# Column tiles for the short token tile, a pooling input in two halves, and head scores issued in pairs

## The edit

Products of tile 4 with 512 columns are cut into four of 128 columns; quarter i is written to partitions 32i to 32i+31 of the bank, and its readers take four blocks. The pooling input is made in two halves of 272 tokens for each of the four groups of channels. The scores of heads 2i and 2i+1 of the two mechanisms with eight heads are issued one right after the other, in the step of the even head; they contract over rows 0 to 63 and 64 to 127 of TensorE. VectorE still reads the odd head's scores one step later. For the differential heads both banks are now claimed before the first of the two scores is issued.

```diff
+HALF = NTOK // 2
...
+def tail_blocks(c, n):
+
+    return [(slice(DEC * (i // P), DEC * (i // P) + DEC), slice(i, i + P)) for i in range(c, c + n, P)]
...
+def scores_at(mech, g):
+
+    t, hd = divmod(g, HEADS[mech])
+    if mech == "diff":
+        return [(t, hd, 0), (t, hd, 1)]
+    return [(t, hd, 0), (t, hd + 1, 0)] if hd % 2 == 0 else []
...
 (order in which banks are filled)
-            plan += [(("u", f), "act") for f in range(4)]
-            plan += [((x,), "act") for x in ("us", "hist", "pool_p", "pool_s")]
+            plan += [(("u", f, i), "act") for f in range(4) for i in range(2)]
+            plan += [((x,), "act") for x in ("hist", "pool_p", "pool_s")]
...
-                plan += [((mech, "s", *divmod(g, HEADS[mech]), c), "dve")
-                         for c in range(2 if mech == "diff" else 1)]
+                plan += [((mech, "s", t, hd, c), "dve") for t, hd, c in scores_at(mech, g)]
...
 (TensorE, projections)
                 for k in range(KC):
-                    last = nc.tensor.matmul(b[0:ROWS[t], 0:n], xT[:, k, tok(t)], w[:, k, 0:n],
-                                            start=(k == 0), stop=(k == KC - 1))
+                    if t == NT - 1 and n == 512:
+                        for part, cols in tail_blocks(0, n):
+                            last = nc.tensor.matmul(b[part, 0:P], xT[:, k, tok(t)], w[:, k, cols],
+                                                    start=(k == 0), stop=(k == KC - 1))
+                    else:
+                        last = nc.tensor.matmul(b[0:ROWS[t], 0:n], xT[:, k, tok(t)], w[:, k, 0:n],
+                                                start=(k == 0), stop=(k == KC - 1))
...
 (TensorE, pooling input)
-                    b = fill(("u", f))
-                    if f == 0:
-                        xT_ready(0, NT - 1)
-                    for k in range(KC):
-                        last = nc.tensor.matmul(b[:, :], weights(S_U)[:, k, P * f:P * f + P], xT[:, k, 0:SEQ],
-                                                start=(k == 0), stop=(k == KC - 1))
-                    last.then_inc(bank_filled, 1)
-                b = fill(("us",))
-                for f in range(4):
-                    for k in range(KC):
-                        last = nc.tensor.matmul(b[:, DEC * f:DEC * f + DEC],
-                                                weights(S_U)[:, k, P * f:P * f + P], xT[:, k, SEQ:NTOK],
-                                                start=(k == 0), stop=(k == KC - 1))
-                last.then_inc(bank_filled, 1)
+                    for i in range(2):
+                        b = fill(("u", f, i))
+                        xT_ready(0, 2 if i == 0 else NT - 1)
+                        for k in range(KC):
+                            last = nc.tensor.matmul(b[:, 0:HALF], weights(S_U)[:, k, P * f:P * f + P],
+                                                    xT[:, k, HALF * i:HALF * i + HALF],
+                                                    start=(k == 0), stop=(k == KC - 1))
+                        last.then_inc(bank_filled, 1)
...
 (TensorE, scores)
-                    for c in range(2 if mech == "diff" else 1):
-                        b = fill((mech, "s", t, hd, c))
+                    both = [(hd, c, fill((mech, "s", t, hd, c))) for t, hd, c in scores_at(mech, g)]
+                    for hd, c, b in both:
...
 (TensorE, output products)
-                    w = weights(slots[k // 4], 4)
-                    last = nc.tensor.matmul(b[0:ROWS[t], :], mixT[:, k, tok(t)],
-                                            w[:, k % 4, 512 * j:512 * j + 512],
-                                            start=(k == 0), stop=(k == KC - 1))
+                    w = weights(slots[k // 4], 4)[:, k % 4, 512 * j:512 * j + 512]
+                    if t == NT - 1:
+                        for part, cols in tail_blocks(0, 512):
+                            last = nc.tensor.matmul(b[part, 0:P], mixT[:, k, tok(t)], w[:, cols],
+                                                    start=(k == 0), stop=(k == KC - 1))
+                    else:
+                        last = nc.tensor.matmul(b[0:ROWS[t], :], mixT[:, k, tok(t)], w,
+                                                start=(k == 0), stop=(k == KC - 1))
...
 (ScalarE, readers; those of VectorE change in the same way)
+            def rows_copied(dst, b, t):
+
+                if t < NT - 1:
+                    return nc.scalar.copy(dst, b)
+                for part, cols in tail_blocks(0, 512):
+                    last = nc.scalar.copy(dst[:, cols], b[part, 0:P])
+                return last
```

More of the change, by code:

```diff
@@ L74, with scores_of_step @@
 LAG = {"dsa": 2, "sb": 3, "diff": 2}
+def scores_at(mech, g):
[3 more added lines that the diff above has]
+    return [(t, hd, 0), (t, hd + 1, 0)] if hd % 2 == 0 else []
+def scores_of_step(mech, g):
+    t, hd = divmod(g, HEADS[mech])
+    return [(t, hd, c) for c in range(2 if mech == "diff" else 1)]
 def schedule():
@@ L198, in schedule, with bank_plan @@
     return placed
-def bank_plan(steps):
+def bank_plan(steps, scores_at):
     plan = []
@@ L243, in stream_kernel @@
     steps = schedule()
-    plan = bank_plan(steps)
+    plan = bank_plan(steps, scores_at)
     NB = 6
@@ L248, in stream_kernel @@
     rank, last_rank = {}, {"act": 0, "dve": 0}
-    for key, who in plan:
+    for key, who in bank_plan(steps, scores_of_step):
         last_rank[who] += 1
@@ L578, in w_out_load @@
                       .then_inc(slot_in[slots[j]], 16)
-            w_out_load(w_out_even, OUT_EVEN, (lambda: sp.wait_ge(bank_filled, number[("us",)] + 1),
+            w_out_load(w_out_even, OUT_EVEN, (lambda: sp.wait_ge(bank_filled, number[("u", 3, 1)] + 1),
                                               lambda: None))
@@ L796, in step_u @@
                     b = fill(key)
-                    taken(pe, ("us",))
+                    taken(pe, ("u", 3, 1))
                     for f in range(4):
@@ L1151, in step_P @@
                     act.wait_ge(out_rows, 16 * (2 * NT + t))
-                    read(nc.scalar.copy(rows[0:r, 0:512], b[0:r, :]))
+                    read(rows_copied(rows[0:r, 0:512], b, t))
                 elif item == "v":
@@ L1163, in step_P @@
                         act.wait_ge(out_filled, head_no("sb", 3 if t < 4 else 4, 7) + 1)
-                    read(nc.scalar.copy(vodd[0:r, own_block(t), :], b[0:r, :]))
+                    read(rows_copied(vodd[0:r, own_block(t), :], b, t))
                 elif item == "kT":
@@ L1311, in step_u @@
                 for f in range(4):
[L1312 to L1315, removed]
+                    b = filled(act, ("u", f, 0))
+                    read(nc.scalar.copy(uT[:, f, HIST:HIST + HALF], b[:, 0:HALF]))
+                    b = filled(act, ("u", f, 1))
+                    nc.scalar.copy(uT[:, f, HIST + HALF:HIST + SEQ], b[:, 0:SEQ - HALF])
+                    read(nc.scalar.copy(uT[:, f, USAM:UEXT], b[:, SEQ - HALF:HALF]))
                 b = filled(act, ("hist",))
@@ L1422, in rope_products, with rope_block @@
                 r = ROWS[t]
+                if t == NT - 1 and n >= P:
+                    for part, cols in tail_blocks(c, n):
+                        last = rope_block(bank_ap[part, 0:P], t, P, at_ + cols.start - c)
+                    return last
+                return rope_block(bank_ap[0:r, c:c + n], t, n, at_)
+            def rope_block(src, t, n, at_):
+                r = ROWS[t]
                 hd = n // HD
-                x4 = bank_ap[0:r, c:c + n].rearrange("p (h s e) -> p h s e", s=2, e=32)
+                x4 = src.rearrange("p (h s e) -> p h s e", s=2, e=32)
                 for table, dst in ((cos, ropeA), (sin, ropeB)):
@@ L1448, in step_P @@
                     rope_products(b, t, 256, 256, 128)
-                    read(nc.vector.tensor_copy(vdsa[0:r, own_block(t), :], b[0:r, 128:256]), key)
+                    v = b[tail_blocks(P, P)[0][0], 0:P] if t == NT - 1 else b[0:r, 128:256]
+                    read(nc.vector.tensor_copy(vdsa[0:r, own_block(t), :], v), key)
                 elif item == "ki":
@@ L1460, in step_P @@
                         dve.wait_ge(out_rows, 16 * 2 * NT)
-                    read(nc.vector.tensor_copy(rows[0:r, 512:1024], b[0:r, :]), key)
+                    if t == NT - 1:
+                        for part, cols in tail_blocks(0, 512):
+                            last = nc.vector.tensor_copy(rows[0:r, 512:1024][:, cols], b[part, 0:P])
+                        read(last, key)
+                    else:
+                        read(nc.vector.tensor_copy(rows[0:r, 512:1024], b[0:r, :]), key)
                 elif item == "q" or (item == "k" and mech == "diff"):
@@ L1623, in step_y @@
                 hh = h[0:ROWS[t], t, 512 * j:512 * j + 512]
-                read(tt(hh, b[0:ROWS[t], :], hh, ALU.add), key)
+                if t == NT - 1:
+                    for part, cols in tail_blocks(0, 512):
```

(4 more changed lines are left out.)

## What the kernel has to compute

```python
# even layer
u, q, k, v, qi, ki, wi = split(rmsnorm(h) @ w_in)
a_out = pool_mix(concat(pool_hist, u)) * pool_scale      # windowed means, four groups of 128 channels
b_out = dsa_attend(rope(q), rope(qi), wi, rope(k), v, rope(ki))   # 8 heads, keys chosen by top-k of an index score
h += concat(a_out, b_out) @ w_out
# odd layer
sq, sk, sv, dq, dk, dv = split(rmsnorm(h) @ w_in)
c_out = sb_attend(sq, sk, sv)                            # stick-breaking, 8 heads
d_out = diff_attend(rope(dq), rope(dk), dv)              # differential, 4 heads with two score maps each
h += concat(c_out, d_out) @ w_out
# every layer
h += hier_moe(rmsnorm(h))                                # 16 experts, each token goes to two
# end
y = rmsnorm(h)
```

## Where the time went without the edit

| | before |
|---|---|
| median time | 1511.06 us |
| profiled execution, its own time | 1508.31 us |
| its span | 1506.5 us |
| TensorE (PE) busy | 1349.0 us, 90% |
| weight loads (PEld) busy | 921.2 us, 61% |
| VectorE (DVE) busy | 466.6 us, 31% |
| ScalarE (ACT) busy | 281.8 us, 19% |
| GpSimd (POOL) busy | 165.7 us, 11% |
| share of PE in the chain that ended last | 79% |
| mean granted clock of TensorE | 0.915 |

### Its profile

How to read it: one execution, slowest core, us unless ns; L and a number is a source line. 1 busy time by engine, 2 the same in 40 slices (tenths; PEclk the granted TensorE clock), 3 DMA queues, 4 the chain that set the end, 5 groups by cost and what they waited for, 6 DMA issues and landing times.

```text
span 1506.5 us, 31470 instructions
## 1 busy us (share of the span) xinstructions
PE 1349.0 (90%) x13871; PEld 921.2 (61%) x13871; DVE 466.6 (31%) x1125; ACT 281.8 (19%) x694; POOL 165.7 (11%) x216
## 2 busy tenths in 40 slices
PE   6999999996999999948999998989997899999970
PEld 3655445546888898924444454434554789988860
DVE  3047883223001000025345552234544101000006
ACT  2012332210000000012344431122311000000013
POOL 0033210001000000020111221110000100000004
PEclk9898889895999999978999998999987899999995
DMA  9300100008999999872000401011004999999944
GB/s 281 120 9 5 61 2 1 28 32 294 354 400 405 394 399 395 337 281 98 21 15 8 171 15 42 21 65 58 28 15 186 318 393 405 400 395 396 390 135 163
DMA packets 72920, 283.80 MB, mean 188 GB/s; under 512 B 19694, under 2 KB 23838, under 8 KB 64587
## 3 DMA queue, kind: packets, MB, share of 16 engines
q1 hardware_dynamic: 56190, 237.94, 41.2%
q0 software_dynamic: 9216, 31.11, 5.9%
q10 hardware_dynamic: 7372, 12.65, 2.4%
HBM read 257.20 MB, written 24.48 MB: 187 GB/s over the span
## 4 chain that ended last, share of the span: by engine, by line
PE 79%; DVE 8%; issue 7%; DMA 3%; POOL 2%; ACT 1%; ACTq 0%; POOLq 0%; SPq 0%; DVEq 0%
PE bank L1004 23%; PE bank L762 17%; PE bank L933 10%; PE bank L1018 6%; PE bank L1022 5%; PE bank L858 3%; PE bank L889 3%; PE bank L990 2%; PE bank L779 2%; PE bank L867 2%; DVE h L1781 1%; PE bank L942 1%; POOL slot L1920 1%; PE bank L769 1%; DVE xT L1418 1%
## 5 line engine op out<-in xcount | busy, mean ns | idle before, releaser
L1004 PE MATMUL bank<-arena,slot 128*64 128x96 f32 x8192 | 354.5, 248 | 9.7 <-issue 9.5
L1004 PEld LDWEIGHTS bank<-arena,slot 128*64 128x64 f32 x8192 | 344.8, 138 | 17.3 <-issue 14.1
L762 PE MATMUL bank<-slot,xT 128*128 128x512 f32 (+1 forms) x640 | 300.4, 626 | 0.9 <-issue 0.9
L762 PEld LDWEIGHTS bank<-slot,xT 128*128 128x128 f32 (+1 forms) x640 | 114.9, 184 | 160.5 <-issue 159.2
L1018 PE MATMUL bank<-slot,arena 128*32 128x384 f32 x1536 | 174.1, 488 | 2.2 <-ACT arena L1292 2.0
L1022 PE MATMUL bank<-slot,arena 128*32 128x128 f32 (+1 forms) x1024 | 174.0, 327 | 0.2 <-issue 0.2
L933 PE MATMUL bank<-slot,normed 128*128 128x512 f32 (+1 forms) x320 | 150.1, 626 | 0.9 <-ACT normed L1254 0.5
L1765 DVE TENSOR_TENSOR arena<-arena,bank 128x384 f32<-128x384 f32 x32 | 17.7, 554 | 358.6 <-ACT arena L1284 358.6
L1022 PEld LDWEIGHTS bank<-slot,arena 128*32 128x32 f32 x1024 | 108.9, 110 | 20.6 <-issue 1.9
L933 PEld LDWEIGHTS bank<-slot,normed 128*128 128x128 f32 (+1 forms) x320 | 57.9, 186 | 79.8 <-issue 78.7
L858 PE MATMUL bank<-arena 64*128 64x128 f32 (+4 forms) x240 | 85.6, 499 | 3.3 <-DVE stats L1529 1.6
(11 more groups left out here) (171 smaller groups left out, 1163.0 us busy)
## 6 DMA issues: line engine op xcount, KB each, us to landing
slot<-in_moe_w SPq DMA_DIRECT2D x96, 2048.0 KB, 17.5
slot<-in_w_in_odd SPq DMA_DIRECT2D x6, 2048.0 KB, 11.0
expert_rows<-arena ACTq DMA_DIRECT2D x32, 288.0 KB, 9.7
slot<-in_w_in_even SPq DMA_DIRECT2D x3, 2048.0 KB, 15.9
slot<-in_w_out_even SPq DMA_DIRECT2D x2, 2048.0 KB, 10.4
normed_rows<-slot POOLq DMA_DIRECT2D x8, 512.0 KB, 2.9
out<-arena POOLq DMA_DIRECT2D x16, 256.0 KB, 2.3
slot<-in_w_out_odd SPq DMA_DIRECT2D x2, 2048.0 KB, 8.6
```

What stands on the lines that cost most here:

```text
L762: last = nc.tensor.matmul(b[0:ROWS[t], 0:n], xT[:, k, tok(t)], w[:, k, 0:n], start=(k == 0), stop=(k == KC - 1))
L1004: last = nc.tensor.matmul(bank[c:c + P // 2, b, CAP * m:CAP * m + CAP], weights(w[par])[:, k, P * m + c:P * m + c + P // 2], xgT[:, par, k ...
```

## Expected

TensorE was taken to bound the kernel where the change acts, on the chain for 79% of the span. Savings of 50, 7 and 15 us, 72 us together, less 9 us gave 1448 us, range 1425 to 1470.

## Timing with the edit

Run time went down by 4.7%.

The changed kernel takes 1440.96 us (median of 4 runs, 1438.11 to 1442.15) against 1510.82 us beside it: a ratio of 0.9531, 95% interval 0.9504 to 0.9557, so about 70 us less.

What follows compares the result with a forecast made beforehand.

Steps and rivals of the forecast that it cites:

- The short tile's products: Twelve 512-column products at lines 762 and 933: four quarters side by side take 2.8 us instead of 6.95, about 50 us saved.
- the allowance: 9 us taken off the 72 us for short reads on VectorE and ScalarE and attention-stream savings that turn into waits.
- The pooling input in halves: Pooling input: 29.3 us plus 9.3 us for 64 tiny products become about 31 us in two equal halves, 7 us less.
- The paired scores: Scores of 40 pairs of non-differential heads: row halves run at once, 0.74 us a pair, could save 30 us.
- the half that was counted: Half of the paired scores' 30 us, since VectorE and GpSimd often pace the heads in those stages.
- The way to a slower kernel: Odd head's early score holds one of six banks, TensorE waits at nearly every pair; about 1525 us, slower at 0.03.
- The other fear: Slower case, about 1525 us with the bank waits: 64 small weight loads cost more than the streaming saved.

## Review

### Why the prediction was right

The forecast was 1448 us, in a range of 1425 to 1470 us, and 1440.96 us were measured. The main cause of the 70 us is that the short tile's twelve 512-column products now run as four 128-column quarters side by side. TensorE's busy time for them fell from 87.8 to 27.3 us; that part alone made the kernel 46.8 us faster (1463.18 against 1509.94 us). With the same quarters run one after the other, in the otherwise changed kernel, they were busy 85.8 us and the kernel took 1482.66 us, 42 us more than the changed one.

**The short tile's products: mechanism right, both sizes of the term off.** The prediction counted 6.95 us for a product before, and 2.8 us after by pricing a quarter's instruction at 43 ns, the mean of the experts' half-width products: 50 us over twelve. Over all twelve a product went from 87.8 / 12 = 7.32 us to 27.3 / 12 = 2.28 us, 60.5 us in all. In the output products, at full clock, an instruction took 29 ns and a product 1.85 us. The slip in the price was to carry over nanoseconds an instruction: two experts' instructions of 96 columns share the time, 48 columns each, while four quarters of 128 columns share it, 32 each. Scaled by that, 43 x 32 / 48 = 29 ns. At 0.90 ns for each column of its share, both are near the unsplit product of the chain before, with 13.91 us / 32 = 435 ns for an instruction of 512 columns, 0.85 ns a column. In the section "Measured speedup vs the span model" of its page "TensorE: Matmul & The Clock Gate", the Trainium skill gives 2.38 times for three column tiles; by this trace four gave 13.91 / 3.70 = 3.76 times, and these products were not run with three.

**Busy time saved isn't time saved: right, but more was lost than the allowance.** The prediction took 9 us off for short reads and for savings that would turn into waits. With the column tiles alone TensorE spent 61.2 us less on the twelve products, and 46.8 us came through. The stretches that hold them, before and with the column tiles alone, show where the rest went:

| stretch | TensorE's time for its products | length of the stretch |
|---|---|---|
| third tile of the sparse attention, two products | 8.5 us less | 0.7 us more |
| fourth stick-breaking tile, three | 15.4 us less | 11.2 us less |
| third differential tile, three | 16.9 us less | 16.8 us less |
| each pair of output products, up to the first product behind the router | 10.2 us less | 8.0 and 9.1 us less |

The stretches sum to 44.4 us; the other 2.4 us came elsewhere. In the sparse attention VectorE's key selection sets the pace (VectorE busy 34.4 of 38.7 us before). With about half the selection rounds left out that stretch fell to 34.0 us without the tiles and 30.7 us with them, so there the products saved 3.3 us, and the tiles' whole gain rose to 57.2 us. What sets the pace in the stick-breaking tile is told below.

Behind the output products the split reads account for 1.2 and 1.1 us of the loss. VectorE adds the two products to the running sum and then copies the inputs of the router. Its lines before, then after the change (start, us):

```profile
337.02 0.68 DVE L1624 TENSOR_TENSOR h<-bank,h 32x512 f32<-32x512 f32 x1 [6.26 <-PE bank L933]
337.73 1.42 DVE L1418 TENSOR_TENSOR xT<-bank,params 128x512 f32<-128x512 f32 x2
```

```profile
306.12 2.38 DVE L1672 TENSOR_TENSOR h<-bank,h 32x128 f32<-32x128 f32 x8
308.54 1.42 DVE L1449 TENSOR_TENSOR xT<-bank,params 128x512 f32<-128x512 f32 x2
```

One add of 512 columns took 0.68 us; four of 128 columns take 1.19 us, and the eight of both products now come back to back. So TensorE waited 2.5 us in the first layer and 2.4 us in the second before the router's first product, instead of 1.3 us, with the whole change and with the column tiles alone. In the first layer of the latter kernel that product also took 2.91 instead of 1.93 us, at a granted clock of 0.62 instead of 1.00.

**The pooling input in halves: right.** 7 us were predicted, TensorE spent 7.4 us less, and the part alone gave 9.1 us with an interval of 5.7 to 12.4 us.

**The paired scores: mechanism right, the half that was counted a little low.** 30 us of TensorE time were to be saved, and 30.8 us were; 15 us were counted, and the part alone gave 20.4 us. The rest became waits: TensorE idled 17.2 us ahead of the scores instead of 3.3 us (17.3 us with the pairs alone). One place is plain in the chain that ended last of the changed kernel (start, us), in the fourth stick-breaking tile:

```profile
789.87 1.01 POOL slot L1971
...
790.97 0.70 DVE slot L1560
...
792.31 0.69 DVE slot L1594
...
793.02 1.23 DVE slot L1599
...
794.33 1.27 POOL slot L1971
...
799.07 1.26 POOL slot L1971
800.34 3.42 issue
...
803.79 1.27 POOL slot L1971
805.06 3.67 issue
...
808.77 1.26 POOL slot L1971
810.03 3.42 issue
...
813.49 1.26 POOL slot L1971
814.76 3.42 issue
...
818.22 1.27 POOL slot L1971
```

GpSimd's subtraction comes once a head, from 799 us on every 4.7 to 5.0 us, and no matmul stands between. The first lines show what does: VectorE's read of the next head's scores (L1560), a sum (L1594) and a scan (L1599) for the head before it, then the subtraction again. So the heads are paced by the chain through VectorE and GpSimd. Before the change TensorE's projections and scores stood on the chain of this stretch. Eight heads at 4.7 us make 37.6 us, about the stretch's 37.4 us. The column tiles alone reached 37.5 us from 48.6 us, and the pairs alone 43.8 us; together they stay at 37.4 us. So what the pairs save there is lost beside the tiles: 4.8 us by these two profiles, but the stretch took 46.2 us with the halves alone, which change nothing in it, so 2 to 5 us. It's in line with the 6.4 us by which the three parts together (69.9 us) stay behind their sum (76.3 us), a difference that isn't clear of noise itself.

**The way to a slower kernel: seen, but small.** It was feared that the early score of the odd head would hold a bank and keep TensorE waiting for VectorE. The waits of TensorE in the changed kernel (total us, times, longest) show waits of that line:

```profile
PE bank L876 <- DVE slot L1560: 7.5, 5, 3.3
...
PE bank L876 <- DVE stats L1575: 5.6, 3, 2.6
```

Eight waits, 13.1 us, not one at nearly every one of 40 pairs, and less than the 30.8 us that pairing freed. Whether a bank or an earlier wait held each of them wasn't tried. The other fear, the many small weight loads, didn't come true: they ran under the products, as the 3.70 us for 128 instructions shows.

**The total: near by luck in part.** The prediction let 87 us of TensorE's time (50 for the products, 7 for the pooling input, 30 for the pairs) become 63 us of the kernel's; measured, 60.5 + 7.4 + 30.8 = 98.7 us became 69.9 us. The saving of the products was 10.5 us larger than counted and the losses were larger too, and the two errors partly cancelled: the forecast of 1448 us met 1440.96 us. Of the allowance, the short reads were the smaller piece: VectorE was busy 5.5 us longer and ScalarE 0.7 us longer in the whole kernel, and 1.2 and 1.1 us show as longer waits of TensorE behind the output products. In "PSUM Bottleneck" on its page "TensorEngine Tiling (Array Packing)", the Trainium skill warns that copies out of PSUM may become the limit after tiling; the trace agrees behind the output products, where eight reads in a row take 2.38 us, while the larger limits were the key selection and the stick-breaking chain.

### What to carry to other kernels

Products with few output rows leave most of TensorE's columns idle: cut the streamed columns into pieces for separate column tiles, and price them by streamed columns over tiles running at once, not by the nanoseconds of an instruction of another shape. Before counting the saving, ask for each stretch which engine sets the pace: here the stretches where TensorE stood on the chain paid most or all of it, the one paced by selection rounds paid nothing, and the one with a chain of small operations a head paid until that chain was the limit. Two savings in one stretch don't add once its floor is reached. Readers of a split result pay for every piece: count them where they stand behind the last product.

### What the runs showed of the hardware

The same product can take nearly twice its time at a lower clock. In the changed kernel, the same 64 instructions of a short tile's projection took 3.60 us after TensorE had waited 1.6 us for ScalarE, and 1.95 us 14 us later (start, us):

```profile
164.14 3.60 PE L783 MATMUL bank<-slot,xT 128*32 128x128 f32 x64 [1.59 <-ACT slot L1212]
178.41 1.95 PE L783 MATMUL bank<-slot,xT 128*32 128x128 f32 x64
```

The stretches of its timeline that hold them, and that of two output products (columns as above: length, busy time of PE, PEld, DVE, ACT and POOL, then the granted clock, the third number from the end):

```profile
164.20:167.60 3.40, 3.40 (x64) 3.09 (x64) 1.81 (x3) 1.46 (x3) 0.00 (x0) 0.51 0.02 5
178.50:180.30 1.80, 1.80 (x64) 1.60 (x65) 1.73 (x4) 0.71 (x3) 1.50 (x6) 1.00 0.04 9
302.90:306.40 3.50, 3.50 (x128) 3.35 (x127) 1.63 (x6) 1.56 (x4) 0.00 (x0) 1.00 0.03 5
```

0.51 is close to the lower level of 1.2 GHz for the whole product, 1.00 is 2.4 GHz. Three of the eight projections ran at 0.51 to 0.57 and took 3.2 to 3.6 us, which is why the eight average 2.49 us. Over the third tile's stretch the granted clock was 0.97 before and 0.72 after the change, while TensorE's busy time there fell from 35.3 of 38.7 us to 30.7 of 39.4 us. No run shows which of the pauses brought the clock down.

The last line shows weight loads and products at once: 128 loads of 32 columns and 128 products in 3.5 us, both busy nearly all the time, though all of them use the full 128 rows. Side by side isn't needed for that: with the same quarters one after the other in the same 32 columns, loads and products were both busy for 7.08 of 7.08 us of an output product.
